# A two-layer hybrid trunk with routed experts: dummy matmuls in the routing, first gathers off the table itself, an earlier load for the sample group's key projection

## What was changed

Three edits. A function `keep_busy(n)` issues n matmuls of 512 columns from constants into bank 0 of `PS`, whose result nobody reads: five ahead of the last tile's `turn`, five ahead of the wait for `r_chosen`, four behind a new wait for `r_pos` (VectorE raises it when it has read bank 0), two behind the fold of the table, in each layer. In `pool_experts` the four asked gathers take their indices from `table` directly, without the copy to `idx2`; the first two come ahead of the loads of the plan, and the semaphore of the copies starts four higher. And `wukT` now lies in `kv1` where `qT` was, is loaded as soon as the last unit's query projection is done, and the gathers for sequence 1, which overwrite it, wait for the projection's end (`d_ql`); TensorE itself now waits for `a_yt` and `a_qns`, which until now stood ahead of the load.

```diff
@@ -53,6 +53,7 @@
 SUBS = PAGE // SLOTS
 ROW = KV_RANK + ROPE
 CONV_C = 31
+WUK_AT = 1096
 EARLY_TAPS, UNIT_TAPS = 7, 6
 OD_W, OD_B, OD_G, OD_LB, OD_S, OD_N = 0, 31, 32, 33, 34, 274
 
@@ -191,7 +192,8 @@
             CT2, KT = sb("CT", [P, 2, 2, 512]), sb("KT", [P, 4, P])
 
             CT = [CT2[:, 0, :, :], CT2[:, 1, :, :]] + [peT[:, a, 0:PROMPT].rearrange("p (r k) -> p r k", r=2) for a in range(2)]
-            wukT = [x[0:NOPE, :].rearrange("p (h r) -> p h r", h=4) for x in (lng, lnb)]
+            kvflat = kv1[:, :, :].rearrange("p k t -> p (k t)")
+            wukT = [kvflat[0:NOPE, WUK_AT + 1024 * n:WUK_AT + 1024 * (n + 1)].rearrange("p (h r) -> p h r", h=4) for n in range(2)]
             Pd, PTd = lng[:, :].rearrange("p (h n) -> p h n", h=2), lnb[:, :].rearrange("p (h a b) -> p h a b", h=2, b=P)
             qlat = sb("qlat", [P, 2, SEQS, QS])
             qpz = sb("qpz", [P, SEQS, 4, QS])
@@ -534,6 +536,11 @@
                 ins = nc.tensor.matmul(PS[:, mix_bank(t) + n, :], yT[:, (k + 4 * l) % KD, rows(t)], wo[:, k, n * 512:(n + 1) * 512],
                                        start=(first and k == ks[0]), stop=(last and k == ks[-1]))
             return ins
+
+        def keep_busy(n):
+
+            for _ in range(n):
+                nc.tensor.matmul(PS[:, 0, :], ones, cst[:, C_ONE:C_ONE + 512], start=True, stop=True)
 
         def pe_mix(pe, l):
 
@@ -635,6 +642,8 @@
             route_partial(t + 1)
             mix_piece(t + 2, 1, ks[6:], False, True, l).then_inc(sem("m_mm"), 1)
             route(NT - 2)
+            pe.wait_ge(sem("m_ps"), 9 * l + 2 + NT - 1)
+            keep_busy(5)
             turn(NT - 1)
             route_partial(NT - 1)
             route(NT - 1)
@@ -772,6 +781,7 @@
             by_place = starts[:, :].rearrange("p (e g) -> p g e", g=GROUPS)
             D(TT(pos[:, :, :].rearrange("p t (g e) -> p t g e", g=GROUPS), PS[:, 0, 0:NT * EXPERTS].rearrange("p (g e t) -> p t g e", g=GROUPS, t=NT),
                  by_place.unsqueeze(1).broadcast_to([P, NT, GROUPS, PER_GROUP]), ALU.add))
+            dve.sem_inc(sem("r_pos"), 1)
             for k, oh in enumerate((oh1, oh2)):
                 D(TT(tmp[:, :, :], pos[:, :, :], oh[:, :, :], ALU.mult))
                 D(TR(destf[:, :].rearrange("p (t k) -> p t k", k=2)[:, :, k:k + 1], tmp[:, :, :], AX.X, ALU.add))
@@ -821,12 +831,15 @@
             nc.scalar.activation(glanes, PS[:, 4, 0:NB], ACT.Copy).then_inc(sem("r_lanes"), 1)
 
         def pe_route(pe, l):
+            keep_busy(5)
             pe.wait_ge(sem("r_chosen"), l + 1)
             a, before = (rt[n][:, :, :].rearrange("p t e -> p (t e)") for n in (8, 3))
             upto = cum[:, 0:NT, :].rearrange("p t e -> p (t e)").rearrange("p (e t) -> p t e", t=NT)
             nc.tensor.matmul(PS[:, 1, 0:EXPERTS], ones, upto[:, NT - 1, :], start=True, stop=True)
             nc.tensor.matmul(PS[:, 0, 0:NT * EXPERTS], tri, a, start=True, stop=False)
             nc.tensor.matmul(PS[:, 0, 0:NT * EXPERTS], ones, before, start=False, stop=True).then_inc(sem("r_count"), 1)
+            pe.wait_ge(sem("r_pos"), l + 1)
+            keep_busy(4)
             for q in range(2 * NT):
                 j = q % 4
                 if q % 6 == 0:
@@ -835,6 +848,7 @@
             ins.then_inc(sem("r_table"), 1)
             pe.wait_ge(sem("r_lanes"), 2 * l + 1)
             nc.tensor.matmul(PS[:, 3, 0:NB], cst[:, C_FOLD:C_FOLD + P], lanes, start=True, stop=True).then_inc(sem("r_table"), 1)
+            keep_busy(2)
             pe.wait_ge(sem("r_place"), 4 * l + 4)
             pe.wait_ge(sem("n_tpo"), 1 + 18 * l + NT)
             for q in range(2 * NT):
@@ -887,6 +901,7 @@
         def pool_experts(pool, l):
 
             u = f"e{l}_"
+            pool.sem_inc(sem(u + "idx"), 4)
             pool.wait_ge(sem("m_kept"), l + 1)
             pool.wait_ge(sem("r_plan"), l + 1)
             x, y = (a.rearrange("t (q c) -> (t q) c", q=QU) for a in (xm[l], acc[l]))
@@ -894,17 +909,15 @@
             def fetch(i, n):
                 nc.gpsimd.tensor_copy(idx2[:, n:n + 1], table[:, bass.ds(i * 2 + n, 1)]).then_inc(sem(u + "idx"), 1)
 
-            def gather(n):
+            def gather(n, idx):
                 pool.indirect_dma_start(out=gx[n], out_offset=None, in_=x,
-                                        in_offset=bass.IndirectOffsetOnAxis(ap=idx2[:, n:n + 1].bitcast(U32), axis=0)
+                                        in_offset=bass.IndirectOffsetOnAxis(ap=idx.bitcast(U32), axis=0)
                                         ).then_inc(sem(u + f"gx{n}"), 16)
 
-            def ask(i, n):
-                pool.wait_ge(sem(u + "xtb"), i * 2 + n + 1)
-                fetch(i, n)
-                pool.wait_ge(sem(u + "idx"), i * 2 + n + 1)
+            def ask(g):
+                pool.wait_ge(sem(u + "xtb"), g + 1)
                 part(pool)
-                gather(n)
+                gather(g % 2, table[:, g:g + 1])
 
             def granule(i, n, slot):
                 g = i * 2 + n
@@ -912,7 +925,7 @@
                 fetch(i + 2, n)
                 pool.wait_ge(sem(u + "idx"), g * 2 + (4 + 1))
                 part(pool)
-                gather(n)
+                gather(n, idx2[:, n:n + 1])
                 give(i, n, slot)
 
             def give(i, n, slot, back=0):
@@ -924,10 +937,12 @@
                 pool.indirect_dma_start(out=y, out_offset=bass.IndirectOffsetOnAxis(ap=idxy[:, slot:slot + 1].bitcast(U32), axis=0),
                                         in_=ysb[slot], in_offset=None, compute_op=ALU.add).then_inc(sem(u + f"yb{slot}"), 16)
 
+            for g in range(2):
+                ask(g)
             pairs = pairs_of(pool)
             quads, rest = rounds_of(pool)
-            for g in range(4):
-                ask(g // 2, g % 2)
+            for g in range(2, 4):
+                ask(g)
             with pool.Fori(0, quads) as j:
                 for b in range(2):
                     for n in range(2):
@@ -1608,8 +1623,7 @@
             return PS[:, 6 + s, h * KV_RANK:(h + 1) * KV_RANK]
 
         def sp_sample(sp):
-            sp.wait_ge(sem("a_yt"), 2 + 32)
-            sp.wait_ge(sem("a_qns"), 8)
+            sp.wait_ge(sem("a_proj"), 1 + 4)
             for n in range(2):
                 sp.dma_start(wukT[n], io["wukT"][:, 4 * n:4 * n + 4, :]).then_inc(sem("in_attn_w"), 16)
             sp.wait_ge(sem("o_sum"), 3)
@@ -1642,8 +1656,7 @@
             pool.wait_ge(sem("o_mm"), 10 + 48)
             for h in range(2):
                 gather(0, h)
-            pool.wait_ge(sem("a_yt"), 2 + 32)
-            pool.wait_ge(sem("a_qns"), 8)
+            pool.wait_ge(sem("d_ql"), 1)
             for h in range(2):
                 gather(1, h)
             pool.wait_ge(sem("d_qa"), 2)
@@ -1667,6 +1680,8 @@
                         ins = nc.tensor.matmul(PS[c * QS:(c + 1) * QS, bank, 0:CW], ones[:, 0:QS], x[:, g, c * CW:(c + 1) * CW], start=(g == 0), stop=(g == 3))
             ins.then_inc(sem("o_sum"), 1)
             pe.wait_ge(sem("in_attn_w"), 64)
+            pe.wait_ge(sem("a_yt"), 2 + 32)
+            pe.wait_ge(sem("a_qns"), 8)
             for r in range(2):
                 for h in range(HEADS):
                     ins = nc.tensor.matmul(PS[:, 6 + r, h * SAMPLE:(h + 1) * SAMPLE], wukT[h // 4][:, h % 4, r * P:(r + 1) * P], qns[:, h, :], start=True, stop=True)
```

## The program it belongs to

```python
def reference(...):                      # DEPTH = 2 layers: layer 0 even, layer 1 odd
    for l in range(DEPTH):
        # layer 0: short convolution + gated linear recurrence; layer 1: convolution module + latent attention
        mp, ms = mixer(xp, ...), mixer(xs, ...)
        xp = layer_norm(ALPHA * xp + mp, ln_mix_g[l], ln_mix_b[l]); xs = ...
        xp = layer_norm(ALPHA * xp + moe(xp, w_router, b_router, w_exp_in[l], w_exp_out[l]), ...); xs = ...

def moe(x, ...):
    scores = sigmoid(xt @ w_router)                    # 16 experts in 4 groups of 4
    grp = argmax(top_k(scores + b_router by group, 2)[0].sum(-1))
    expert_idx = the best two experts inside that group
    gate = scores of those two, divided by their sum
    # tokens sorted by expert, each expert's list padded to whole blocks:
    xb = x_pad[tok_buf]
    yb = (silu(xblk @ w_in[e][gate half]) * (xblk @ w_in[e][up half])) @ w_out[e]
    return sum over the two experts of gate * yb

def mla_attend / odd_mixer (layer 1):
    q_lat = einsum('bthn,rhn->bthr', q_nope, w_uk)     # the key projection, moved to the query's side
    s = (q_lat . ckv + q_pe . kpe) * ATTN_SCALE, causal;  o_lat = softmax(s) . ckv
    y_d = einsum('bthr,rhv->bthv', o_lat, w_uv)        # 8 heads; the sample group has 4096 cached rows in pages
```

## Where the time went without the edit

| | |
|---|---|
| median of 3 runs | 2197.51 us (2195.07 to 2198.41) |
| the profiled execution | 2196.68 us, its span 2194.8 us |
| TensorE busy | 2008.5 us, 92% of the span |
| VectorE, ScalarE, GpSimd busy | 964.5, 445.7, 506.7 us |
| mean granted clock of TensorE | 0.957 |
| routing of layer 0, of layer 1 | about 449 to 492 us, about 1717 to 1759 us |
| from prompt to sample attention | about 1361 to 1390 us |

### One profiled run, no edit

The page is one execution under the profiler, slowest core; times in us unless marked ns, Lnnn a source line. Parts: engine busy times, 40 slices in busy tenths (PEclk is TensorE's granted clock), DMA queues, the critical chain, the costliest instruction groups (busy, mean ns, idle before and its releaser), DMA issues. The chain is left out here.

```text
span 2194.8 us, 52179 instructions
## 1 busy us (share of the span) xinstructions
PE 2008.5 (92%) x20968; PEld 1313.5 (60%) x20968; DVE 964.5 (44%) x1919; ACT 445.7 (20%) x918; POOL 506.7 (23%) x701
## 2 busy tenths in 40 slices
PE   9999999949999999699998997899899599999992
PEld 5666654437777776466555554666544377777771
DVE  2434243452222222589667778344534622222225
ACT  2322221110000000411125554333311200000003
POOL 0000000005555555011010000011000055555551
PEclk9999999969999999799999999899999699999996
DMA  5111206249988993711030001555062489888955
GB/s 163 49 39 30 96 15 236 106 180 329 351 274 295 325 339 48 267 48 34 10 130 7 7 0 50 209 216 200 16 249 98 185 306 363 284 279 259 338 133 187
DMA packets 147041, 370.56 MB, mean 169 GB/s; under 512 B 13168, under 2 KB 72704, under 8 KB 144880
## 3 DMA queue, kind: packets, MB, share of 16 engines
q1 hardware_dynamic: 111568, 284.48, 34.6%
q0 software_dynamic: 32080, 80.02, 14.1%
q10 hardware_dynamic: 3280, 4.45, 0.5%
HBM read 318.54 MB, written 50.38 MB: 168 GB/s over the span
## 5 line engine op out<-in xcount | busy, mean ns | idle before, releaser
L338 PE MATMUL PS<-xT,W 128*128 128x352 f32 x960 | 285.2, 459 | 1.0 <-DMA xT<-in_xT 0.5
L924 POOL DMA_INDIRECT acc<-yst,idxy x150 | 242.1, 1614 | 128.7 <-POOL idxy L921 117.2
L1016 DVE STREAM_TRANSPOSE yst<-yst 128x256 f32<-128x256 f32 x150 | 66.9, 446 | 410.5 <-PE PS L952 404.5
L338 PEld LDWEIGHTS PS<-xT,W 128*128 128x128 f32 x960 | 182.4, 190 | 103.1 <-issue 2.0
L534 PE MATMUL PS<-wo,yT 128*128 128x512 f32 x512 | 234.0, 605 | 0.8 <-ACT zG L349 0.8
L952 PE MATMUL PS<-xT,yst 128*32 128x256 f32 x3648 | 212.2, 384 | 4.3 <-DVE yst L1016 3.3
L963 PE MATMUL PS<-w,yst 128*32 128x256 f32 x3360 | 203.8, 379 | 1.9 <-DVE yst L1031 1.9
L997 ACT ACTIVATE yst<-PS 128x128 f32<-128x128 f32 x150 | 41.5, 277 | 734.5 <-PE PS L952 734.5
L898 POOL DMA_INDIRECT yst<-xm,idx x154 | 154.4, 1003 | 123.4 <-POOL idx L895 120.9
L952 PEld LDWEIGHTS PS<-xT,yst 128*32 128x32 f32 x3648 | 143.9, 111 | 60.5 <-issue 8.4
L952 PE MATMUL PS<-yT,yst 128*32 128x256 f32 x3072 | 175.9, 379 | 0.1
(11 more groups left out here) (406 smaller groups left out, 2387.2 us busy)
## 6 DMA issues: line engine op xcount, KB each, us to landing
xT<-in_w_exp_in SPq DMA_DIRECT2D x24, 2048.0 KB, 15.8
w<-in_w_exp_out SPq DMA_DIRECT2D x22, 2048.0 KB, 16.9
yT<-in_w_exp_in SPq DMA_DIRECT2D x20, 2048.0 KB
wo<-in_w_exp_in SPq DMA_DIRECT2D x20, 2048.0 KB
xrn<-in_w_exp_out SPq DMA_DIRECT2D x10, 2048.0 KB, 16.3
W<-in_w_in_even SPq DMA_DIRECT2D x20, 512.0 KB, 4.0
xm<-xrn SPq DMA_DIRECT2D x18, 512.0 KB, 2.7
acc<-xrn SPq DMA_DIRECT2D x18, 512.0 KB, 4.0
```

The lines of the kernel that those rows point to most:

```text
L338: ins = nc.tensor.matmul(PS[:, n % 5, 0:CW], W5[:, p, k, :], xT[:, k, c * CW:(c + 1) * CW], start=(k == 0), stop=(k == KD - 1))
L924: pool.indirect_dma_start(out=y, out_offset=bass.IndirectOffsetOnAxis(ap=idxy[:, slot:slot + 1].bitcast(U32), axis=0), in_=ysb[slot], in_o ...
L1016: nc.vector.transpose(xtb[:, :, :].rearrange("p k t -> p (k t)"), gx[n]).then_inc(sem(u + "xtb"), 1)
```

## Expected

It took TensorE, busy 92% of the span, as the bound wherever it idles or runs slowly. Dummies 5.1, gathers 4.3 and key projection 9.9 sum to 19.3 us off 2196.68: 2177.4, at the median 2178; range 2171 to 2185.

## On the chip

Change in run time: -0.88%.

The changed kernel took 2177.91 us (median of four, 2173.67 to 2179.27) against 2197.96 for the kernel before on the same chip: a ratio of 0.9912, 95% interval [0.9898, 0.9925], some 19 us off. The profiled execution was the fastest of the four, 2173.67 us with a span of 2171.8, so in the two profiled executions 23.0 us lie between before and after, three more than between the medians.

The account below looks back on a forecast made before the run.

Parts of the forecast that it names:

- Key projection: Sample stage: early load ends TensorE's 7.09 us wait; 9.4 us off up to L1681, 9.9 in all, between 7 and 12.5.
- First gathers: Table to first granule: gathers start 2.3 to 2.9 us earlier, gain capped by the gates (L842); 4.3 us in two layers.
- Half of the 1.68: Routing's transposes, partial logits and fold: full clock would give 1.68 us a layer; the clock falls among them, so 0.8.
- 6.25 against the hole of 6.09: Second five dummies, ahead of the counting: begun at half clock they take 6.25 us in a 6.09 us hole, holding 0.2.
- Counting gives 0.9 less 0.2: Counting matmuls behind the second five dummies: full clock gives 0.9 us a layer, less 0.2 of holding.
- The four in the third hole run full: Four dummies between VectorE's positions and the table's matmuls run at full clock, 3.5 of the 5.3 us.
- The table 0.2: Fold of the table at full clock: table earlier by 0.2 us a layer, since its VectorE step had waited 0.20.
- The first granule half of its gain, 0.85: First expert granule after the routing: half of what full clock would give it, 0.85 us a layer.
- (a): Rival: clock stays full through the routing; 24 to 27 us off, 2171 to 2174; chance 16%.
- (b): Rival: dummies run at half clock and hold the routing's chain, up to 4.6 us a layer; 2184 to 2194; 17% with (d).
- (c): Rival: slower than before, sequence 1's moved gathers landing after 1396.9, where seven microseconds were spare; chance 3%.
- (d): Rival: dummies don't move the clock or the early load is held, so one part is missing; 2184 to 2188; 17% with (b).

Follow-up runs that it names:

- e_dummy: The kernel before with only the sixteen dummy matmuls per layer and the r_pos wait added; 2195.45 us, ratio 0.9996.
- e_dummy_long: The kernel before with the dummies alone, but four instead of two behind the table and two more behind the gates' matmuls; 2193.26 us.
- e_gather: The kernel before with only the first gathers taking their indices straight from the table; 2193.38 us.
- a_seq1late: The changed kernel with sequence 1's gathers held until sequence 0's first weighted values, GpSimd's query fills ahead of them; 2187.66 us.
- a_defer: The changed kernel with the spread of the module's statistics moved into sequence 0, two matmuls at a time; 2176.16 us, ratio 0.9895.
- a_nodummy: The changed kernel without its dummies and r_pos, early gathers and early load kept; 2183.70 us.
- a_late: The changed kernel with only the last two groups of dummies, four and two, per layer; 2179.99 us.
- a_turns: The changed kernel with each dummy matmul replaced by seven 128x128 transposes of the unit matrix; 2178.69 us.
- a_more: The changed kernel with 7, 6, 5 and 3 dummies per layer instead of 5, 5, 4 and 2; 2175.00 us.
- a_best: The changed kernel with the statistics' spread moved into sequence 0 and 7, 6, 5 and 3 dummies per layer; 2174.09 us, ratio 0.9893.

## Afterwards

### Why the prediction was right, point by point

**Key projection: right, by the chain that it named.** L1681's successor started 4.85 us behind the sums' end instead of 14.60: 9.75 us, 9.4 taken. The step that was off is the clock in the projection: I let it fall after 2 us and so had the projection end last; it ran at full clock throughout (3.76 us, bound 3.6), and TensorE then waited 0.84 us for the reciprocal. That is the 9.8 of the better end. Behind it 0.57 us were won, 0.5 taken. Alone it came to 9.1 us by sequence 1, as the clock fell in sequence 0, and to 7.7 [4.6, 10.5] measured; beside the gathers 9.7. The profiled execution of the changed kernel was the best of its kind: the sample stage took 213.6 us there and 213.6 to 215.7 in the seven profiles with the early load and all else in this stage as in the change, against 224.5 to 225.6 in the four without it (before, e_dummy, e_dummy_long, e_gather), on average 10.4 less. The 9.9 of the forecast lies among these.

**First gathers: right in size, too narrow in mechanism.** 4.3 taken, capped by the gates at 2.4 and 1.9. The granule started 2.3 and 1.9 us sooner behind the table in the changed kernel. There the cap held as described in layer 1 only (no idle time ahead of L967); in layer 0 the granule waited 0.42 us for VectorE's transpose. The step that missed something is "that caps the gain": by closing the hole ahead of the granule the gathers also hand it a better clock (e_gather, 0.7 and 0.6 us). Alone they gave 5.2 by the rows, 4.0 measured.

**Dummies: right in sum, wrongly split.** I took 2.55 a layer. Over the six routings with sixteen dummies and early gathers (the changed kernel, a_seq1late, a_defer) against the four with early gathers and none (e_gather, a_nodummy, 33.3 us), it is 1.8 a layer; the profiled execution had 3.5 and 1.7 (33.3 less 29.83 and 31.60), and the medians with and without them differ by 5.8 in two. By terms:
- *"Half of the 1.68"* ahead of the counting: 1.53 and 0.87 in the two layers; which half is chance, as the clock falls elsewhere in each.
- *"6.25 against the hole of 6.09"*: layer 1 did that, 6.60 us and 0.2 of holding.
- *"Counting gives 0.9 less 0.2"*: 0.8 and 0.7, from the start of L838 to the end of L840 and less the holding.
- *"The four in the third hole run full"*: in layer 1 they did (3.70 us); in layer 0 they met the drop at 468.3, at no cost to the chain. The drops were looked for ahead of the fold and of the first granule; layer 1 had them there, layer 0 didn't.
- *"The table 0.2"*: wrong. From the end of the counting to the table it is 10.83 us after and 10.86 before; the table waits for VectorE's steps, at either clock of TensorE. That also forgave a_late its long dummies. VectorE's extra semaphore increment, taken as zero, cost 0.12 us there (0.15 us from L782 to its next step, 0.03 before).
- *"The first granule half of its gain, 0.85"*: 1.8 and 0.4 (in layer 1 it ran from 1732.45 to 1737.25). This term is not the dummies' own. In e_dummy it was 0.1 and -0.2, and it came with the early gathers, or with four more dummies.

The rise "3.7 us" at half clock was taken from one row and treated as a constant. Behind the start of dense dummies the clock was full again after 4.2 us (layer 1 of the changed kernel), after 5.7 (a_turns) and after 6.0 (a_late).

**How much of the hit is luck.** That 2178 met 2177.91 to a tenth is chance: the four runs spread over 5.6 us. And the forecast added up three terms. Alone they gave 0.9, 4.0 and 7.7 us, 12.6 of the 19.3: the dummies' term came true because the gathers stood beside it, a dependence that the forecast doesn't name.

**The rivals.** (a), full clock throughout, came true in none of the six routings with sixteen dummies and early gathers, which stood at half clock for 3.4 to 13.6 us, 9.6 on average; layer 0 of the changed kernel came nearest. With the larger counts it came true in one of four (a_more, layer 1), and the average is 3.4 us. The Trainium skill, "TensorE: Matmul & The Clock Gate", section Why this matters for your kernels, asks for short idle gaps between matmul bursts. The trace agrees in direction: the larger counts, which leave shorter holes, had less half clock. Short gaps alone weren't enough: ahead of the drop at 468.3 TensorE's idle times had been 1.70 and 1.81 us, with three short matmuls between. (b), dummies that hold the chain, showed too, but small: 0.2 us in layer 1 here, and at most 1.1 behind VectorE's choice in any routing (a_defer, layer 0: the choice was ready at 467.16, the counting began at 468.24), which is past the microsecond that the forecast named as a sign of being wrong, though in another kernel's profile. (c) had a spare of 7.7 us until both halves had landed, near the 7 that were taken, and a price of a little more than one for one. (d), one part missing: a_nodummy is that case, 2183.7, a little under the 2184 to 2188 that were given for it.

### What to carry over

Before pricing two edits on one chain as a sum, ask whether one sets the conditions of the other: dummies that keep a clock are worth little while a hole longer than they fill stands behind them, and shortening that hole is worth more than its own length. Work that an engine does to keep its clock did best here (a_more, a_best) when it was dosed to end just ahead of each hole's end, and what it can win is bounded by the engine that really ends the hole (here VectorE, for the table). When a wait is taken away, price the next one in the chain; here the reciprocal was visible in the timeline before, and it was what stood last after.

### What was not expected of the hardware

- The same instructions fell to half clock at other places in each layer and run: routings with sixteen dummies took 29.8 to 32.9 us, those with twenty-one 29.6 to 30.4, those before 35.5 to 36.3. The price of such a stretch, read from one profile, is good to a microsecond or two, no better.
- Transposes raise the clock: from half to full 5.7 us after the start of a run of 35 transposes with nothing else on TensorE.
- A gather whose indices come straight from VectorE's table starts 0.87 and 0.78 us behind it (layers 0 and 1), where it had been 3.18 and 2.84 us with three loads of the plan and a copy in between (0.90 of them from copy to gather). Loads and copy were taken out of the way together, so what each is worth isn't shown.
